# Half slabs and the two halves of the own block, each stored as one contiguous stretch

### What does this kernel compute?

```python
hn = rms_norm(h, norm1[i])
proj = hn @ w_in[i]            # D_MODEL = 1024 rows, 8 chunks of 128
u_conv, u_pool, q, k, v, gates = jnp.split(proj, splits, axis=-1)
y_a = conv_module(u_conv, ...)
...
h = h + mixed @ w_o[i]
h = h + gated_conv_mlp(rms_norm(h, norm2[i]), w_up[i], ffn_dw_w[i], ffn_dw_b[i], w_down[i])
```

### What does the change do?

The bytes of the two halves of each of the first three slabs are put one half behind the other in device memory, and `x_own` becomes two arrays. Before, one half of a slab was 128 pieces of 2 KB at a pitch of 4 KB, and one half of `x_own` 128 pieces of 2,592 or 2,560 bytes at a pitch of 5,152 bytes. After it, each half is one stretch of memory. Sizes, destinations, the order of the transfers and all waits stay.

```diff
-    x_own_d = nc.dram_tensor("x_own", [P, KC + KC * TC], f32, kind="ExternalInput").ap()
+    x_own_d = nc.dram_tensor("x_own", [P, KC + KC // 2 * TC], f32, kind="ExternalInput").ap()
+    x_own_rest_d = nc.dram_tensor("x_own_rest", [P, KC // 2 * TC], f32, kind="ExternalInput").ap()
...
-            e.dma_start(own_block[:, 0:own_half], x_own_d[:, 0:own_half]).then_inc(x_own_in, 16)
+            def half_of(i, half):
+
+                return stream_d[i].rearrange("p n -> (p n)").rearrange("(a p n) -> a p n", a=2, p=P)[half]
+
+            e.dma_start(own_block[:, 0:own_half], x_own_d).then_inc(x_own_in, 16)
             for i in range(HALVED):
                 first_half = raw_of(STREAM[i])[:, 0:KC // 2, :].rearrange("p k n -> p (k n)")
-                e.dma_start(first_half, stream_d[i][:, 0:SLAB // 2]).then_inc(first_half_in[i], 16)
-            e.dma_start(own_block[:, own_half:], x_own_d[:, own_half:]).then_inc(x_own_rest_in, 16)
+                e.dma_start(first_half, half_of(i, 0)).then_inc(first_half_in[i], 16)
+            e.dma_start(own_block[:, own_half:], x_own_rest_d).then_inc(x_own_rest_in, 16)
             for i, name in enumerate(STREAM):
                 if i < HALVED:
                     rest = raw_of(name)[:, KC // 2:KC, :].rearrange("p k n -> p (k n)")
-                    e.dma_start(rest, stream_d[i][:, SLAB // 2:SLAB]).then_inc(raw_in[slot_of[name]], 16)
+                    e.dma_start(rest, half_of(i, 1)).then_inc(raw_in[slot_of[name]], 16)
...
+    for i in range(HALVED):
+        halves = slabs[i].reshape(P, 2, -1).transpose(1, 0, 2)
+        slabs[i] = np.ascontiguousarray(halves).reshape(slabs[i].shape)
```

More of the change, by code:

```diff
@@ L1621 @@
         past = np.concatenate([ordered[:, :, a:b].reshape(P, -1) for a, b in zip(bounds, bounds[1:])], axis=1)
-        own = np.concatenate([norm1_columns, window[:, :, s.OWN:].reshape(P, -1)], axis=1)
-        in_maps.append({"x_own": own, "x_past": np.ascontiguousarray(past),
+        own = window[:, :, s.OWN:].reshape(P, 2, -1)
+        in_maps.append({"x_own": np.concatenate([norm1_columns, own[:, 0]], axis=1),
+                        "x_own_rest": np.ascontiguousarray(own[:, 1]), "x_past": np.ascontiguousarray(past),
                         "weights": weights, "params": params, "inv_count": inv_count,
```

### What did one profiled run look like?

One profiled execution on the slowest core, in us unless ns is written; L12 is line 12 of the kernel. 1 busy time (PEld: TensorE's weight loads), 2 busy tenths in 40 slices (PEclk: granted clock), 3 DMA queues, 4 the chain that ended last, 5 costly groups with the idle time before them and its releaser, 6 DMA issues.

```text
span 350.0 us, 6307 instructions; the slowest of 8 cores (347.9 to 350.0 us)
## 1 busy us (share of the span) xinstructions
PE 342.5 (98%) x2546; PEld 323.7 (92%) x2546; DVE 177.6 (51%) x391; ACT 152.6 (44%) x279; POOL 87.1 (25%) x75
## 2 busy tenths in 40 slices
PE   8999999999999999999999999999999999999993
PEld 8899999999999988888887999999999999999992
DVE  1365898999723323544445541066444344334442
ACT  1245645203225826555444003386544444444534
POOL 3020553305322201000000211154434423443320
PEclk9999999999999999999999999999999999999998
DMA  7999999773357125333100999988999999990001
GB/s 165 313 350 314 348 309 326 216 229 124 115 180 239 64 86 212 122 123 120 63 0 22 253 325 348 349 299 250 302 323 324 306 317 305 328 338 8 3 0 60
DMA packets 20765, 74.16 MB, mean 212 GB/s; under 512 B 2304, under 2 KB 2560, under 8 KB 20352
## 3 DMA queue, kind: packets, MB, share of 16 engines
q1 hardware_dynamic: 20592, 73.50, 65.0%
q10 hardware_dynamic: 144, 0.26, 0.2%
HBM read 73.22 MB, written 0.52 MB: 211 GB/s over the span
## 4 chain that ended last, share of the span: by engine, by line
PE 93%; DMA 3%; SPq 2%; ACT 1%; issue 0%; DVE 0%; ACTq 0%
PE psum L1506 25%; PE psum L1277 16%; PE psum L1244 9%; PE psum L1246 9%; PE psum L1245 9%; PE psum L1480 4%; PE psum L1525 3%; PE psum L1531 3%; PE psum L1527 3%; DMA raw<-weights 3%; PE psum L1410 2%; PE psum L1322 2%; PE psum L1452 2%; PE psum L1396 1%; PE psum L1439 1%; SPq L622 1%
## 5 line engine op out<-in xcount | busy, mean ns | idle before, releaser
L1506 PEld LDWEIGHTS psum<-hn_normed,raw 128*128 128x128 f32 x672 | 78.7, 190 | 1.7
L1506 PE MATMUL psum<-hn_normed,raw 128*128 128x130 f32 x672 | 79.2, 275 | 0.0
L607 POOL TENSOR_TENSOR slab_lo<-raw,slab_hi 128x768 fp32r<-128x768 f32 x24 | 43.6, 1816 | 68.0 <-ACT slab_hi L886 68.0
L1277 PE MATMUL psum<-xg,raw 128*128 128x130 f32 (+2 forms) x368 | 46.6, 281 | 1.1 <-DMA raw<-weights 1.0
L1277 PEld LDWEIGHTS psum<-xg,raw 128*128 128x128 f32 x368 | 44.4, 191 | 1.9 <-DMA raw<-weights 1.8
L1206 DVE SCALAR_TENSOR_TENSOR acc<-psum,cols,acc 128x128 f32<-128x128 f32 x48 | 16.8, 350 | 47.5 <-ACT acc L917 47.5
L917 ACT ACTIVATE acc<-psum,cols 128x128 f32<-128x128 f32 x48 | 19.3, 452 | 30.3 <-PE psum L1506 30.1
L1244 PE MATMUL psum<-x_hi,wk_hi 128*128 128x256 f32 (+1 forms) x80 | 25.1, 314 | 0.0
L886 ACT ACTIVATE slab_hi<-raw 128x1024 fp32r<-128x1024 f32 x24 | 24.9, 1042 | 0.0
L1245 PE MATMUL psum<-x_lo,wk_hi 128*128 128x256 f32 (+1 forms) x80 | 24.3, 304 | 0.0
L1246 PE MATMUL psum<-x_hi,wk_lo 128*128 128x256 f32 (+1 forms) x80 | 24.3, 303 | 0.0
(11 more groups left out here) (201 smaller groups left out, 689.0 us busy)
## 6 DMA issues: line engine op xcount, KB each, us to landing
raw<-weights SPq DMA_DIRECT2D x114, 512.0 KB, 6.3
early_raw<-weights SPq DMA_DIRECT2D x13, 512.0 KB, 13.7
x_past<-x_past SPq DMA_DIRECT2D x2, 1024.0 KB, 16.1
raw<-weights SPq DMA_DIRECT2D x6, 256.0 KB, 7.5
x_past<-x_past SPq DMA_DIRECT2D x1, 1088.0 KB, 19.7
final_g<-final_norm SPq DMA_DIRECT2D x1, 512.0 KB, 5.7
x_past<-x_past SPq DMA_DIRECT2D x1, 384.0 KB, 10.8
own_block<-x_own SPq DMA_DIRECT2D x1, 324.0 KB, 3.6
```

The source lines that it names most:

```text
L607: e.tensor_tensor(slab_lo[j % SPLITS][:, part], raw_of(("down", j))[:, :, :].rearrange("p k n -> p (k n)")[:, part], slab_hi[j % SPLITS][: ...
L1277: last = e.matmul(psum[:, unit_bank(u), 0:TC - t0], w[:, k, :], xg[:, k, t0:TC], start=k == 0, stop=k == KC - 1)
L1506: last = e.matmul(psum[:, UP_BANKS[j % 3] + which, 0:T], w[:, k, :], normed[:, k, :], start=k == 0, stop=k == KC - 1)
```

### What were the times without the change?

| what | value |
|---|---|
| median of 3 runs | 352.34 us |
| the profiled execution, its time | 351.76 us |
| the profiled execution, its span (core 6) | 350.0 us |
| spans of the 8 cores | 347.9 to 350.0 us |
| TensorE busy | 342.5 us (98%) |
| VectorE / ScalarE / GpSimd busy | 51% / 44% / 25% |
| DMA moved | 74.16 MB, mean 212 GB/s |
| share of TensorE in the chain that ended last | 93% |
| share of DMA in that chain | 3% |

### Faster or slower?

The edit hardly moved the run time (-0.26%).

With the change the kernel took 351.56 us against 352.21 us before (medians of 18 runs each). The ratio of the comparable executions is 0.9974, with a 95% interval of 0.9961 to 0.9986, so the gain is 0.5 to 1.4 us, 0.9 us by the ratio.

The account below looks back on a forecast made before the run. The prediction took TensorE to be bound by the arrival of the opening transfers until 17.07 us, with only its waits, 1.8 us, to give back. Likeliest sum: 352.34 - 0.5 = 351.8 us, range 350.6 to 353.2 us.

Parts of the forecast that it names:

- the stretch: The seven or so transfers opening the queue, where TensorE was said to be bound by their arrival until 17.07 us.
- 1.8 us at most: Estimate of all TensorE idle time in the opening, weight loader's waits included; with all of it gone, 350.5 us.
- The mis-sized term: Time off TensorE's opening waits if neighbouring addresses fill part of the rate dip: a few tenths to 1 us.
- the likeliest case: 0.5 us off TensorE's opening waits, carried to the end: 352.34 - 0.5 = 351.8 us; 0.74 chance within 0.5%.
- 279 GB/s first: Rate of the same strided halves at 2.5 to 5 us, so the stride alone does not make the dip.
- the same number of packets: Pieces stay 2 KB per partition at the destination, so packet count and time for each should stay about the same.
- the 157 GB/s: The dip: transfer rate in the 2.5 us after 2.5 to 5 us, against 279 before and 298 at 10 to 12.5 us.
- The other side: Neighbouring pieces read by 16 engines collide, rests land 2.2 us later, 354.5 us; chance of over 0.5% slower 0.11.

### Why was the prediction right, and which term was mis-sized?

**What bounds the stretch.** It was said that TensorE waits there for the opening transfers, runs without a gap behind the start of the fourth unit (the first one fed by a whole slab) at 17.07 us, and that only its waits can be given back, 1.8 us at most. This held within 0.1 us. From the start of the fourth unit to the end every core of both traces takes 332.7 to 333.1 us, and the earliest start seen before was 15.16 us, 1.9 us ahead of the slowest. The transfer that this start waited for was the fourth slab, whole and unchanged by the edit; it comes behind the halves in one queue, so halves that take less time bring it earlier (landed at 16.65 us after, 17.03 us before, on the slowest core).

**The main cause of the measured outcome.** It is the contiguous halves of the three weight slabs. With the slab halves alone contiguous the kernel took 350.62 us against 351.62 us before, ratio 0.9965 (0.9951 to 0.9980), and the mean core span (over the cores of all executions, those at a lower clock left out) fell from 349.13 to 348.50 us; with the own block alone split the mean core span was 349.22 us against 349.34 us on another chip, no change that these spans show. In the traces the gain goes with a better share for the slowest core. Before, the two cores of each pair (0 and 1, 2 and 3, and so on) read 180 and 285, 175 and 285, 309 and 179, 169 and 302 GB/s from 5 to 10 us; with the slab halves alone contiguous all eight read 246 to 280. Over 2 to 12 us the slowest core read 221 GB/s before and 260 then. That this share is what moves the slowest core is argued from one trace of each kernel, not shown by a run of its own; in the trace of before two of the four uneven pairs ended within 0.1 us of each other. The Trainium skill says under HBM Reference, Specifications, that the two cores of a pair share one memory's bandwidth and that each gets about its half when both stream. The contiguous halves agree with the even split; the halves as they lay in the kernel before do not (169 and 302 GB/s), and there the measurement decides.

**The mis-sized term.** The prediction took 0.5 us off the waits for the likeliest case; it was 0.9 us by the ratio (0.5 to 1.4) and 0.7 us by the medians of comparable executions. The 0.5 us was a choice between "a few tenths" and 1 us and not worked out, so that it lies at the edge of the interval is in part luck. The sentences behind it were that the same strided halves had gone at 279 GB/s first, so the stride alone does not make the low rate, and that the same number of packets would take about the same time each. The first of them is borne out in part: in two kernels that kept the 4 KB pitch, one with the halves in other places and one with other halves side by side, the pairs shared within a factor of 1.2. The number of packets stayed at 20,765 too. Their time did not: on core 0 before, 366 packets filled 94.1% of the 16 engines' time from 6 to 10 us, 0.941 x 64 / 366 = 0.165 us or 165 ns each; after, 589 packets filled 91.8%, 100 ns each. And the 157 GB/s, read as the rate of the transfers, was one core's share: at 6 to 8 us that core moved 173 GB/s and the other core of its pair 300. The rates of all eight cores, side by side, show a delay on the slowest core that its neighbour did not have.

**A second term that was missing.** Before, 9 of 35 comparable executions on the two chips of the experiments lay above 352.6 us, and each had a core of 351.0 us or more. 13 of 376 core spans had a mean clock of 0.992 or 0.993, all at 351.0 to 351.6 us. In the sets of runs with contiguous slab halves such spans were rarer but not gone: none in 242 where the slab halves alone, or they and the own halves in one array, were contiguous, and one in 222 with the whole change (351.6 us at 0.993, in the execution of 353.35 us). In the two kernels that kept the 4 KB pitch in other places or with other partners there was none in 164, so this part does not need contiguous halves. With both pitches doubled one core showed what such a span can come from: a wait of 2.59 us for a first half, then a granted clock of 0.50 (1.2 GHz) and 2.39 us for matmuls that take 1.25 us; its mean clock was 0.992 and its span 351.8 us. That the rare long spans of before have the same origin is inferred from their clock; there is no trace of such an execution.

**The other side.** Contiguous pieces getting in each other's way, with the second halves of the slabs 2.2 us later and 354.5 us, did not happen. The second halves' median landing was 7.9 to 8.2 us after their issue on every core, against 6.1 to 10.0 before. The mean over the cores hardly moved; the worst did. A slowdown of that size was measured when the halves lay twice as far apart, with the own block's pitch doubled too: ratio 1.0075, 354.46 us.

**What stays open.** The pitch is not the whole cause, and perhaps not the larger part. With the 4 KB pitch kept and only other halves put side by side the ratio was 0.9981 (0.9966 to 0.9996), and with the pitches kept in arrays of their own 0.9983 (0.9964 to 1.0001). So of about 1.0 us that contiguous slab halves bring, some 0.45 us in the medians (351.62 to 351.16, 351.85 to 351.41), and 0.45 of 0.63 us and 0.42 of 0.80 us in the mean core spans, came with the place or the neighbour of the halves alone. In the traces the pairs were uneven only where the two halves of one slab lay side by side and were read 1.9 us apart, which was so in the kernel before and with the own block alone split. Whether that neighbour or the addresses matter, no run tells apart. Why one core of a pair wins is not shown either.

### What carries over to other kernels?

When a program on all cores is bound by its opening transfers, compare the rate and the landing of every core over the first microseconds, not those of the slowest alone: a low rate may be an uneven share, and then a layout that evens it out can help with no byte less. Give the pieces that TensorE waits for first a contiguous source, also where the destination keeps the packets as small as they were. Against contiguous slab halves, 2 KB pieces at a 4 KB pitch, with the slab's other half between them, cost 1.0 us here (351.62 and 350.62 us), and with both pitches doubled 3.7 us (354.46 and 350.75 us, the latter from one execution). And keep the first wait short: behind one of 2.59 us the granted clock fell to 0.50, and the next 8 matmuls took 2.39 us instead of 1.25.

### What did the runs show of the hardware that was not expected?

- Two cores side by side (0 and 1, 2 and 3, and so on) read their halves at 173 and 301 GB/s in the same 2 us when the 2 KB pieces lay at a 4 KB pitch with the other half of the slab between them, and at 294 and 285 GB/s when they were contiguous. With the same pitch but other places the same two cores read 249 and 205 GB/s from 5 to 10 us, with other halves between them 235 and 271.
- Doubling the pitch from 4 to 8 KB (and that of the own halves from 5,152 to 10,304 bytes), with the same packets and the arrays twice as large, moved the mean core span by 2.0 us. The Trainium skill, DMA: Bandwidth & Descriptors, Latency and other measured facts, reports lower rates for large power-of-two row pitches from 512 KiB up and advises padding the pitch or a contiguous layout. The advice of a contiguous layout agrees with these runs, which show a cost at 8 KB already, in the first microseconds and with 2 KB pieces.
- In the kernel before, from 6 to 10 us, a packet took 165 ns on core 0 (366 packets in 94.1% of the engines' time) and 109 ns on core 1 beside it (588 packets in 100.6%). The busy share of the DMA engines (0.94 and 1.01) hardly tells the two apart; the bytes do.
